# The decay differences of the state-space groups: ScalarE Relu with a per-row bias in place of VectorE subtract and minimum

### What is the reference?

```python
def _ssd_chunked(xs, dt, a, b_mat, c_mat, d_skip):
    ...
    da_cs = jnp.cumsum((dt * a).reshape(bsz, nc, q, g, r), axis=2)      # falls along a chunk
    causal = jnp.tril(jnp.ones((q, q), dtype=bool))
    seg = da_cs[:, :, :, None] - da_cs[:, :, None, :]
    decay = jnp.exp(jnp.where(causal[None, None, :, :, None, None], seg, -jnp.inf))
    cb = jnp.einsum('bclgn,bcsgn->bclsg', cc, bc)
    y_diag = jnp.einsum('bclsgr,bcsgrp->bclgrp', cb[..., None] * decay, xdt)
    to_end = jnp.exp(da_cs[:, :, -1:] - da_cs)
    states = jnp.einsum('bcsgn,bcsgrp->bcgrpn', bc, xdt * to_end[..., None])
    chunk_decay = jnp.exp(da_cs[:, :, -1])
    ...
    y_off = jnp.einsum('bclgn,bcgrpn->bclgrp', cc, prev) * jnp.exp(da_cs)[..., None]
    y = (y_diag + y_off).reshape(bsz, seqlen, n_heads, p)
    return y + xs * d_skip[:, None]
```

### What was edited?

The subtraction and the minimum with zero leave VectorE. ScalarE forms instead Relu(row value - `csB`), with the row's value as the bias and a scale of -1, which is the negative of what VectorE formed; the Exp that follows takes a scale of -1. The 16 blocks of a group are done in the same sizes as before, all 16 ahead of the four Exps. ScalarE waits for its own `dec` before it, since `dec` reads `csB`.

```diff
@@ class Signals
-           "cs_diff": ("dti", HG), ...
+           "cs_diff": ("gdn_rounded", HG), ...
@@ scalar_engine, step_s_ends(g)
             act.wait_ge("tend_diff", g + 1)
             do(tend[:], tend[:], ACT.Exp).then_inc(ev("tend"), 1)
+            act.wait_ge("dec", g + 1)
+            act.wait_ge("dt_cols", 1)
+            for h in range(HPG):
+                for t in range(NT):
+                    ins = do(csB[:, h, cc(t)], csB[:, h, cc(t)], ACT.Relu,
+                             bias=cscols[:, t, g * HPG + h:g * HPG + h + 1], scale=-1.0)
+                ins.then_inc(ev("cs_diff"), 1)
             for h in range(HPG):
                 act.wait_ge("cs_diff", HPG * g + h + 1)
-                do(csB[:, h, :], csB[:, h, :], ACT.Exp).then_inc(ev("cs_exp"), 1)
+                do(csB[:, h, :], csB[:, h, :], ACT.Exp, scale=-1.0).then_inc(ev("cs_exp"), 1)
@@ vector_engine, step_s_ends(g)
             tt(tend[:], last, cscols[:, :, g * HPG:(g + 1) * HPG], ALU.subtract).then_inc(ev("tend_diff"), 1)
-            dve.wait_ge("dec", g + 1)
-            dve.wait_ge("tend_diff", g + 1)
-            for h in range(HPG):
-                for t in range(NT):
-                    ins = ts(csB[:, h, cc(t)], csB[:, h, cc(t)], cscols[:, t, g * HPG + h:g * HPG + h + 1], 0.0,
-                             ALU.subtract, ALU.min)
-                ins.then_inc(ev("cs_diff"), 1)
```

More of the change, by code:

```diff
@@ L58 @@
     MIX = {"cbm": ("qk_unit", 2 * HG), "xdt": ("k_used", HG), "tend_diff": ("kb", HG), "xde": ("dts", HG),
-           "cs_diff": ("dti", HG), "s_mixed": ("lt", HG), "c_decayed": ("at", HG), "s_state": ("gbe", HG),
+           "cs_diff": ("gdn_rounded", HG), "s_mixed": ("lt", HG), "c_decayed": ("at", HG), "s_state": ("gbe", HG),
            "s_kept": ("qd", HG), "s_skip": ("gl_diff", HG), "s_gated": ("kdec", HG), "y_sq": ("vb", HG),
```

### What does the profiler show before the change?

One profiled execution on the slowest core, in us unless ns is written; L12 is line 12 of the kernel. 1 busy time (PEld: TensorE's weight loads), 2 busy tenths in 40 slices (PEclk: granted clock), 3 DMA queues, 4 the chain that ended last, 5 costly groups with the idle time before them and its releaser, 6 DMA issues.

```text
span 1503.2 us, 18196 instructions
## 1 busy us (share of the span) xinstructions
PE 1414.7 (94%) x7447; PEld 1144.6 (76%) x7447; DVE 742.7 (49%) x1374; ACT 561.4 (37%) x858; POOL 72.0 (5%) x93
## 2 busy tenths in 40 slices
PE   5989998998999999999998898798999999999998
PEld 3677886887778888888887776577887777777886
DVE  3476443734544333333347675665535555554353
ACT  4451224221333222223233724524225555556231
POOL 3003101310000000000000000000000000000000
PEclk8899998999999999999999989889999999999999
DMA  9232334221613333333332312313343323332321
GB/s 353 71 113 85 99 107 121 81 72 57 210 47 115 95 96 97 98 92 102 91 102 71 113 44 87 94 43 98 84 113 85 85 79 90 85 85 70 99 84 56
DMA packets 220684, 145.33 MB, mean 97 GB/s; under 512 B 7837, under 2 KB 210834, under 8 KB 220090
## 3 DMA queue, kind: packets, MB, share of 16 engines
q1 hardware_dynamic: 217136, 133.48, 30.5%
q10 hardware_dynamic: 3466, 10.70, 2.1%
HBM read 141.98 MB, written 2.18 MB: 96 GB/s over the span
## 4 chain that ended last, share of the span: by engine, by line
PE 82%; DVE 8%; ACT 5%; SPq 2%; issue 2%; DMA 1%; POOL 0%; ACTq 0%; DVEq 0%
PE bank L793 23%; PE bank L795 22%; PE bank L794 22%; PE bank L1069 2%; PE bank L1089 1%; PE bank L949 1%; PE bank L935 1%; ACT w_hi L1164 1%; PE bank L946 1%; PE bank L1078 1%; DVE w_lo L1573 1%; SPq L732 1%; PE bank L831 1%; DVE s_csB L1820 1%; PE bank L1026 1%
## 5 line engine op out<-in xcount | busy, mean ns | idle before, releaser
L1573 DVE TENSOR_TENSOR w_lo<-raw,w_hi 128x1024 fp32r<-128x1024 f32 (+2 forms) x202 | 243.5, 1208 | 390.8 <-ACT w_hi L1164 389.7
L793 PE MATMUL bank<-a_hi,w_hi 128*128 128x512 f32 (+2 forms) x744 | 300.5, 404 | 6.0 <-DVE a_lo L1563 3.1
L795 PE MATMUL bank<-a_hi,w_lo 128*128 128x512 f32 (+2 forms) x744 | 293.4, 394 | 0.0
L794 PE MATMUL bank<-a_lo,w_hi 128*128 128x512 f32 (+2 forms) x744 | 293.4, 394 | 0.0
L793 PE MATMUL bank<-b_hi,w_hi 128*128 128x512 f32 x616 | 253.5, 411 | 7.6 <-DVE b_lo L1559 4.4
L795 PE MATMUL bank<-b_hi,w_lo 128*128 128x512 f32 x616 | 245.1, 398 | 0.0
L794 PE MATMUL bank<-b_lo,w_hi 128*128 128x512 f32 x616 | 244.9, 398 | 0.0
L1164 ACT ACTIVATE w_hi<-raw 128x1024 fp32r<-128x1024 f32 (+2 forms) x202 | 208.5, 1036 | 85.7 <-PE bank L795 73.3
L793 PEld LDWEIGHTS bank<-a_hi,w_hi 128*128 128x128 f32 (+2 forms) x744 | 140.8, 189 | 41.5 <-issue 10.4
L795 PEld LDWEIGHTS bank<-a_hi,w_lo 128*128 128x128 f32 (+2 forms) x744 | 140.5, 189 | 31.9 <-issue 0.3
L794 PEld LDWEIGHTS bank<-a_lo,w_hi 128*128 128x128 f32 (+2 forms) x744 | 141.1, 190 | 28.7
(11 more groups left out here) (349 smaller groups left out, 1694.2 us busy)
## 6 DMA issues: line engine op xcount, KB each, us to landing
raw<-in_w_in SPq DMA_DIRECT2D x100, 512.0 KB, 3.7
raw<-in_w_ada SPq DMA_DIRECT2D x24, 512.0 KB, 4.3
raw<-in_w_gate SPq DMA_DIRECT2D x22, 512.0 KB, 3.6
raw<-in_w_up SPq DMA_DIRECT2D x22, 512.0 KB, 3.7
early<-in_w_ada SPq DMA_DIRECT2D x16, 512.0 KB, 10.4
raw<-in_w_out SPq DMA_DIRECT2D x16, 512.0 KB, 3.9
raw<-in_w_down SPq DMA_DIRECT2D x16, 448.0 KB, 3.7
late<-in_w_ada SPq DMA_DIRECT2D x8, 512.0 KB, 8.2
```

Of the source, the lines that this page charges most:

```text
L793: mm(o, hi_k, x_hi, start=t.start and first_k, stop=False)
L794: mm(o, hi_k, x_lo, start=False, stop=False)
L795: last = mm(o, lo_k, x_hi, start=False, stop=t.stop and last_k)
L1573: tt(w_lo[s][:, 0:size], raw[s][:, 0:size], w_hi[q][:, 0:size].bitcast(F32), ALU.subtract).then_inc(ev("w_split"), 1)
```

### How long did it take before?

| | |
|---|---|
| time, median of 3 runs | 1501.8 us (1498.69 to 1502.99) |
| the profiled execution's own time, and its span | 1504.45 us, 1503.2 us |
| TensorE matmul busy | 1414.7 us, 94% of the span |
| VectorE busy | 742.7 us, 49% |
| ScalarE busy | 561.4 us, 37% |
| mean granted TensorE clock | 0.968 of full speed |
| chain that ended last | TensorE 82%, VectorE 8%, ScalarE 5% |
| `s_csB` L1820 in that chain | 1% |

### Did it help?

Change in run time: +0.75%.

The changed kernel takes 1512.28 us (median of 6 runs, 1510.97 to 1514.27) against 1501.3 us for the kernel before (6 runs, 1498.69 to 1503.21). The ratio is 1.0075, with a 95% interval of 1.0061 to 1.0088: 11 us slower. The profiled execution took 1514.27 us, with a span of 1513.0 us.

The account below looks back on a forecast made before the run. TensorE bounds the kernel but waits on ScalarE in each of four groups; Relus, Exps and waits lengthen that path by 2.1 to 3.0 us a group, 8 to 12 us in all: 1512 us, range 1507 to 1517.

Parts of the forecast that it names:

- Where TensorE runs dry: Once in each of four state-space groups TensorE waits at L1026 for `xde`, 21.5 us in all, on ScalarE, VectorE, then ScalarE.
- VectorE's freed time: After losing its 3.24 us of differences VectorE can do nothing earlier, since its next step `w_lo` needs ScalarE's `w_hi`.
- The size: On ScalarE, Relus, Exps and 0.1 us of waits take 5.9 to 6.8 us against 3.83; 8 to 12 us in four groups.
- The Exps: Four Exps on ScalarE behind the Relus, no longer overlapping anything, at 0.54 us each: 2.2 us.
- the stretch from `dec` to the next ScalarE work: From `dec`'s end to ScalarE's next work: 3.83 us before, growing by 2.1 to 3.0 us a group.
- its largest term: Sixteen Relus on ScalarE, each 0.22 us, or 0.28 us if the bias costs something: 3.6 to 4.5 us.
- its own rule: TensorE, already idle at this place, loses all of the path's growth, 8 to 12 us in four groups.
- A table for Relu: Relu on ScalarE could want a table other than Exp's, which would add more time; no size given.
- The strongest way to the other side: Relus issue at VectorE's 0.20 us, later TensorE waits absorb most of 1.6 us a group: about 1503 us; within 0.3%, 0.10.

### Why was the prediction right?

The prediction was 1512 us within 1507 to 1517 us, and the kernel took 1512.3 us, 11.0 us over the 1501.3 us before.

**The main cause.** In each of the four groups, ScalarE's sixteen Relus and four Exps run one after the other ahead of the next weight split in ScalarE's queue, and TensorE waits for what stands behind that split (`w_hi`, then VectorE's `w_lo`, `xdt`, `xde`, then the matmuls at L1026). Before, VectorE formed the sixteen differences in 3.24 us while three of the four Exps ran beside it; now ScalarE does 4.71 us of Relus first and then all four Exps. TensorE's wait at L1026 grew from 21.5 to 33.3 us, 11.8 us, by 2.85 to 2.99 us in each group, against 11.0 us in the time. That the added ScalarE work is the whole of it, as far as the time can tell, is shown by a run in which VectorE got its old work back on other data, so that only ScalarE's part of the change was left: 1512.4 us, with 33.7 us of that wait. With 92 ns taken off each of the 64 Relus the wait fell by 5.8 us to 27.5 us.

**Where TensorE runs dry.** The prediction read from the wait list and the chain that ScalarE, then VectorE, then ScalarE again held TensorE up. This held: the same wait, at the same line, took all of the growth.

**VectorE's freed time is worth nothing.** The prediction argued that VectorE's next step is `w_lo`, which needs ScalarE's `w_hi`. The trace of the changed kernel shows VectorE idle for 10.57 us ahead of just that instruction.

**The size.** The prediction built a Relu from two Exps of different widths, about 0.83 ns a column and 205 ns fixed, and had one start every 0.22 to 0.28 us; measured are 0.294 us, above the upper end. The Relu itself took 388 ns and not 312 ns. The run without the bias column shows why: the same Relu then takes 296 ns, so the column costs 92 ns an instruction, where the prediction allowed 60 ns at most. The Exps were slightly over-sized, 0.52 us each (2.17 us for a run of four, the last in full) against 0.54 us. Together the stretch from `dec` to the next ScalarE work was predicted at 5.9 to 6.8 us and took 6.90 us, a growth of 3.07 us in the first group and 2.96 us in the third against 2.1 to 3.0 us forecast. So the mechanism was right and its largest term too small: by its own rule, that TensorE loses all of it, the stretch as measured gives 12 us, at the upper end of its 8 to 12 us. That the time came out within 1 us of 1512 us is in part luck, since the sum has no term for the clock, and in the profiled executions about 1.6 us came back through a higher granted clock behind the waits. The Trainium skill, page "ScalarE: Activation LUTs", section "What ACT_TABLE_LOAD costs", gives 93 ns for each operand that is a column of 128 values and an overlap of about 93 ns between instructions; this case's 92 ns for the column and 0.09 us of overlap (388 ns long, one every 0.294 us) agree. By its 280 ns plus 0.833 ns a column, an estimate for this Relu is 387 ns, and the trace has 388 ns.

**A table for Relu.** The prediction named it as an added risk. It did not come: each group has one load of 1283 ns at the `Ch` Exp, as before, and none between the Relus and the Exps. The Trainium skill, the same page, section "Table sets: the hidden batching unit", says that Relu is a filler in every set; this trace agrees for the set of Exp.

**Whether later slack absorbed it.** The strongest way to the other side that the prediction named was that Relus at VectorE's pace of 0.20 us and later slack would swallow the growth. The Relus were slower than that, and TensorE's idle time from the first to the last group grew by 11.8 us, from 31.8 to 43.6 us: no other wait became shorter to pay for it (the next on the list, at L843, is 9.6 us in both). The stage itself grew by 10.2 us, because TensorE's busy time in it was 1.6 us less, for the same 1020 matmuls. Over the first 8 us behind each of the four waits the granted clock was 0.68, 0.74, 0.63 and 0.82 before and 0.65, 0.77, 0.82 and 0.82 in the changed kernel, which is 1.5 us of full clock more.

**What stays open.** With only half of the heads given to ScalarE the wait grew by 2.0 us and yet the time was the old one, 1502.2 against 1502.45 us. A higher granted clock is enough to make up for it: a median of 0.975 over ten runs against 0.973 over 19 runs of the kernel before, an estimated 3 us of 1502 us. Why it was higher there is not shown. With all the Relus and Exps moved behind the next weight split, TensorE's idle time was the old one (31.4 against 31.8 us), while the time was 3.6 us over the kernel before. The wait had moved to later matmuls of the group, at L1042 (14.9 us), and behind it TensorE ran at a granted clock of 0.66 for 5 us in each group, so that its busy time was 4.0 us more. That kernel also had six table loads more, 7.7 us, in the chain that TensorE waits for; what the move would be worth without them is open.

### What carries over to other kernels?

Which engine has the lower busy share (here ScalarE with 37% against VectorE's 49%) does not say which one can take more work: at this place every engine waited on ScalarE's queue, and VectorE had nothing to do with the time it was given. Before moving work between two engines, read the chain where it acts and ask what stands behind the work in the new engine's queue, and what ran beside it in the old. Small instructions with an operand for each row pay their fixed part every time: sixteen blocks of 128 columns cost ScalarE 4.71 us, of which 1.5 us were the bias column alone; and a share of such work may be free where the whole is not (half of the heads: no measurable difference).

### What did the runs show of the hardware that had not been expected?

The bias column adds 92 ns to a ScalarE instruction of 128 columns (388 against 296 ns), almost a third of its length without it.

At each of the four waits at L1026, where TensorE runs dry, the matmuls behind the wait ran at half the clock for a while, before and after the change, and a longer wait did not make that stretch much longer. The windows view of the changed kernel in the first group shows it (stretch; us; busy us and count of TensorE, its weight loads, VectorE, ScalarE and GpSimd; the granted clock; DMA share; GB/s):

```profile
853.00:858.00 5.00, 5.00 (x23) 3.94 (x21) 0.00 (x0) 5.00 (x19) 0.00 (x0) 1.00 0.11 33
858.00:863.00 5.00, 0.21 (x1) 0.00 (x0) 1.01 (x1) 5.00 (x11) 0.00 (x0) 0.82 0.38 105
863.00:868.00 5.00, 2.11 (x5) 1.77 (x6) 4.83 (x8) 0.96 (x2) 0.00 (x0) 0.50 0.00 0
868.00:873.00 5.00, 5.00 (x16) 3.90 (x16) 4.76 (x9) 0.00 (x0) 0.00 (x0) 0.65 0.00 0
```

The clock is full (1.00, the 2.4 GHz level) while TensorE is busy to 858 us, is down to half (0.50, the 1.2 GHz level) when it starts again at 865.89 us after 7.68 us of waiting, and returns within the last stretch. In the kernel before the wait was 4.71 us, and the clock fell to 0.50 just the same; by the two chains the matmuls kept the slow pace from 863.91 to 869.29 us there and from 865.89 to 871.71 us here, 5.4 and 5.8 us. So the price of the slow stretch was there already, and the longer wait added little more than itself. Nor does the length of the wait set that of the slow stretch. In the third group the changed kernel waited 9.49 us, and the kernel with VectorE's work put back 9.62 us; over the 8 us behind the wait they were granted 0.82 and 0.62 (stretch; us; busy us and count of TensorE; the granted clock; DMA share; GB/s), the changed kernel first:

```profile
984.63:992.63 8.00, 8.00 (x29) 0.82 0.00 0
```
```profile
984.91:992.91 8.00, 8.00 (x23) 0.62 0.00 1
```

The kernel before waited 6.64 us there and was granted 0.63. What makes the difference, no run shows.

A second wait in the same group is another matter. With the Relus and Exps moved behind the next weight split, TensorE waited at L1026 and again, later in the group, at L1042. Over the 5 us behind that second wait the granted clock was 0.66 in each group, and the median matmul at L1042 took 417 ns, where it takes 273 ns in the kernel before and in the changed one.
